# One low part in eight of a value stage, made by GpSimd between its row gathers

**Profiler page.** One profiled execution on the slowest core, in us unless ns is written; L12 is line 12 of the kernel. 1 busy time (PEld: TensorE's weight loads), 2 busy tenths in 40 slices (PEclk: granted clock), 3 DMA queues, 4 the chain that ended last, 5 costly groups with the idle time before them and its releaser, 6 DMA issues.

```text
span 2826.8 us, 39850 instructions
## 1 busy us (share of the span) xinstructions
PE 2300.4 (81%) x14809; PEld 2090.0 (74%) x14809; DVE 2102.3 (74%) x2823; ACT 1260.8 (45%) x1885; POOL 719.5 (25%) x394
## 2 busy tenths in 40 slices
PE   7999999999999999999999000013379999999998
PEld 6999999999999888898899000013368877877876
DVE  6785456666645755754569999999966898999995
ACT  4555544444444443543453000259944433444443
POOL 0000000000000100010003886888841234333340
PEclk9999999999999999999999555555589999999999
DMA  7444565544565566554459997999837999999994
GB/s 209 149 149 127 173 185 169 153 149 148 182 188 173 167 191 187 187 177 142 141 188 358 387 397 287 394 384 395 339 125 264 387 393 404 422 422 421 422 414 171
DMA packets 325177, 729.38 MB, mean 258 GB/s; under 512 B 23256, under 2 KB 265136, under 8 KB 267072
## 3 DMA queue, kind: packets, MB, share of 16 engines
q1 hardware_dynamic: 277648, 386.18, 41.2%
q0 software_dynamic: 46912, 340.81, 30.3%
q10 hardware_dynamic: 496, 0.84, 0.1%
HBM read 725.66 MB, written 2.10 MB: 257 GB/s over the span
## 4 chain that ended last, share of the span: by engine, by line
PE 60%; DVE 24%; DMA 9%; issue 4%; ACT 1%; SPq 1%; POOL 0%; DVEq 0%; ACTq 0%; POOLq 0%
PE bank L399 32%; DVE b_u_ring L2056 13%; PE bank L1613 10%; PE bank L422 8%; DMA b_late_row<-in_peer_v,b_idx_all 6%; PE bank L423 4%; DMA b_late_row<-in_peer_u,b_idx_all 4%; DVE b_v_lo L2105 2%; DVE b_late_sum L2130 1%; PE bank L1398 1%; DVE b_w_both L381 1%; PE bank L1283 1%; DVE b_late_row L2121 1%; PE bank L1484 1%; SPq L656 1%
## 5 line engine op out<-in xcount | busy, mean ns | idle before, releaser
L381 DVE TENSOR_TENSOR b_w_both<-b_raw,b_w_both 128x1024 fp32r<-128x1024 f32 x464 | 569.5, 1245 | 464.1 <-ACT b_w_both L376 462.8
L376 ACT ACTIVATE b_w_both<-b_raw 128x1024 fp32r<-128x1024 f32 x464 | 485.2, 1058 | 592.6 <-PE bank L399 398.4
L399 PE MATMUL bank<-b_act_both,b_w_both 128*128 128x256 f32 x4224 | 516.7, 284 | 7.9 <-DVE b_w_both L381 7.9
L399 PEld LDWEIGHTS bank<-b_act_both,b_w_both 128*128 128x128 f32 x4224 | 510.6, 192 | 10.8 <-DVE b_w_both L381 5.8
L748 POOL DMA_INDIRECT b_u_ring<-in_peer_u,b_idx_all x192 | 435.2, 2267 | 144.1 <-DVE b_dots L2056 64.8
L1180 ACT ACTIVATE b_v_hi<-b_v_raw 128x1024 fp32r<-128x1024 f32 x256 | 271.8, 1062 | 418.1 <-PE bank L1613 331.9
L2056 DVE CUSTOM_DVE_ANT_0 b_u_ring<-b_u_ring,b_xnN 128x2048 f32<-128x2048 f32 x192 | 437.2, 2282 | 0.0
L399 PE MATMUL bank<-b_att_both,b_w_both 128*128 128x256 f32 x3072 | 375.2, 284 | 0.0
L399 PEld LDWEIGHTS bank<-b_att_both,b_w_both 128*128 128x128 f32 x3072 | 371.8, 193 | 0.6 <-issue 0.3
L2105 DVE TENSOR_TENSOR b_v_lo<-b_v_raw,b_v_hi 128x1024 fp32r<-128x1024 f32 x256 | 308.4, 1221 | 77.5 <-ACT b_v_hi L1180 77.4
L1613 PE MATMUL bank<-b_v_hi,b_e_hi 128*128 128x512 f32 x1024 | 317.3, 391 | 1.7 <-DVE b_e_lo L2110 1.7
(11 more groups left out here) (331 smaller groups left out, 2785.7 us busy)
## 6 DMA issues: line engine op xcount, KB each, us to landing
b_v_raw<-in_peer_v SPq DMA_DIRECT2D x128, 1024.0 KB
b_raw<-in_w_in SPq DMA_DIRECT2D x208, 512.0 KB, 4.3
b_raw<-in_w_proj_dsa SPq DMA_DIRECT2D x32, 512.0 KB, 3.5
b_raw<-in_w_proj_gla SPq DMA_DIRECT2D x32, 512.0 KB, 3.5
b_raw<-in_w_xk SPq DMA_DIRECT2D x32, 512.0 KB, 4.5
b_raw<-in_w_out SPq DMA_DIRECT2D x32, 512.0 KB, 4.4
b_raw<-in_w_xv SPq DMA_DIRECT2D x32, 512.0 KB, 4.5
b_raw<-in_w_xq SPq DMA_DIRECT2D x32, 512.0 KB, 3.7
```

What stands on the lines that cost most here:

```text
L376: act.activation(w_hi[:, q], raw[:, UQ * c + q], ACT.Copy).then_inc(w_high, 1)
L381: dve.tensor_tensor(w_lo[:, q], raw[:, UQ * c + q], w_hi[:, q].bitcast(F32), ALU.subtract).then_inc(w_split, 1)
L399: mm = pe.matmul(proj[c][:, n], lhs, rhs, start=(q == 0 and n == 0 and k == 0 and t == 0), stop=(q == UQ - 1 and k == UK - 1 and t == 2), ...
```

**Timings so far.**

| what | before |
|---|---|
| median of 3 runs | 2832.49 us (2828.37 to 2844.78) |
| the profiled execution, time and span | 2828.54 us, span 2826.8 us |
| busy over the span | TensorE 81%, VectorE 74%, ScalarE 45%, GpSimd 25% |
| low parts, VectorE, 256 | 308.4 us busy, 1221 ns each |
| high parts, ScalarE, 256 | 271.8 us busy, 1062 ns each |
| late rows, GpSimd's issues, 128 | 212.6 us busy, 1627 and 1695 ns each |
| late rows, VectorE: dot products and sums | 146.4 and 147.9 us busy, 2287 and 2348 ns each |
| 2300 to 2400 us: busy TensorE, VectorE, GpSimd | 93.65, 90.38, 39.06 us of 100; DMA share 0.99, 403 GB/s |
| 2500 to 2600 us: the same | 99.30, 96.26, 37.09 us of 100; DMA share 1.01, 422 GB/s |

**Computes.**

```python
def block(args):
    xb, eb, gb = args
    act = jax.nn.gelu(jnp.einsum('td,tkd->tk', xb, u_tab[eb]))
    return jnp.einsum('tk,tkd->td', gb * act, v_tab[eb])
...
h = h + peer_ffn(rms_norm(h, norm_ffn_g[l]), peer_wq[l], peer_sub_keys[l], peer_u[l], peer_v[l])
return rms_norm(h, norm_final_g)
```

**Patch.** Of every eight steps, the sixth (n % 8 = 5) gets its low part from GpSimd instead of VectorE, counted by a semaphore of its own. GpSimd's program now interleaves: before the low part of step n come all rows whose buffer is freed in a step before n.

```diff
+PER_ROUND = 2 * PER_BATCH
+LOW_BY_POOL_AT = 5
...
+    def lows(n):
+        by_pool = (n + PER_ROUND - LOW_BY_POOL_AT) // PER_ROUND
+        return n + 1 - by_pool, by_pool
+
+    def lows_made(eng, n):
+        by_vector, by_pool = lows(n)
+        eng.wait_ge(sem("v_split"), by_vector)
+        wait(eng, sem("v_split_pool"), by_pool)
+
+    def make_low(eng, n, done):
+        eng.tensor_tensor(v_lo[n % 4], raw_half(n), v_hi[:, n % 2].bitcast(F32), ALU.subtract).then_inc(sem(done), 1)
...  gpsimd
+        def low_by_pool(n):
+            pool.wait_ge(sem("v_high"), n + 1)
+            pool.wait_ge(sem("v_used"), n - 3)
+            make_low(pool, n, "v_split_pool")
+
+        step_of = {m: n for n in range(STEPS) for m in late_at(n)}
+        asked = 0
+        for n in range(LOW_BY_POOL_AT, STEPS, PER_ROUND):
+            while asked < LATE_ROWS and (step_of[max(asked - row_back[asked], 0)] if asked not in ROWS_GROW and asked >= 2
+                                         else max(step_of[asked] - 6, 0)) < n:
+                late_row_in(asked)
+                asked += 1
+            low_by_pool(n)
...  scalar, value_high
-                act.wait_ge(sem("v_split"), n - 1)
+                lows_made(act, n - 2)
...  tensor, values
-                        pe.wait_ge(sem("v_split"), b * 4 * BATCH + n + 1)
+                        if n == LOW_BY_POOL_AT:
+                            pe.wait_ge(sem("v_split_pool"), b + 1)
+                        else:
+                            pe.wait_ge(sem("v_split"), b * (PER_ROUND - 1) + lows(n)[0])
...  vector
-            value_low(n)
+            if n % PER_ROUND != LOW_BY_POOL_AT:
+                value_low(n)
```

More of the change, by code:

```diff
@@ L689, in _ @@
             elif j >= 3:
-                sp.wait_ge(sem("v_split"), 2 * (j - tile_back[j]) + 2)
+                lows_made(sp, 2 * (j - tile_back[j]) + 1)
             where, count = landed(v_landed, tile_place, j)
             sp.dma_start(v_raw[tile_place[j]], v_rows[j * P:(j + 1) * P]).then_inc(where, 16)
-        sp.wait_ge(sem("v_split"), 2 * NKEYS)
+        lows_made(sp, 2 * NKEYS - 1)
         sp.dma_start(gfin, a["norm_final_g"].partition_broadcast(P)).then_inc(sem("final_gain_landed"), 16)
@@ L767, in _, with late_row_in @@
         pool_cols()
-        pool.wait_ge(sem("e_split"), 8)
-        for m in range(LATE_ROWS):
+        def late_row_in(m):
             g, kind, k = LATE[m // (2 * PTOP)], m // PTOP % 2, m % PTOP
+            if m == 0:
+                pool.wait_ge(sem("e_split"), 8)
             if m in ROWS_GROW:
@@ L779, in _ @@
                                     ).then_inc(where, 16)
+        def low_by_pool(n):
[10 more added lines that the diff above has]
+            low_by_pool(n)
+        assert asked == LATE_ROWS
     @block.scalar
@@ L2104, in value_low @@
                 dve.wait_ge(sem("v_used"), n - 3)
-            dve.tensor_tensor(v_lo[n % 4], raw_half(n), v_hi[:, n % 2].bitcast(F32), ALU.subtract).then_inc(sem("v_split"), 1)
+            make_low(dve, n, "v_split")
         def weights_low(b):
```

**Estimate beforehand.** TensorE was taken as nearly the bound in the value stage. New waits of 20 to 40 us less 12 credited gave net 8 to 28, likeliest 15: 2847 us predicted, between 2824 and 2872.

**Effect.** Slower: a run takes 1.3% more time than it did.

| what | before | after |
|---|---|---|
| median | 2833.1 us (2828.37 to 2844.78, 6 runs) | 2869.24 us (2861.32 to 2875.6, 6 runs) |
| ratio to before, 95% interval | | 1.0128 (1.0103 to 1.0153) |
| the profiled execution, time and span | 2828.54, 2826.8 us | 2866.83, 2865.1 us |
| value stage, first matmul to the start of the last | 2088.7 to 2814.6: 725.9 us | 2097.3 to 2852.9: 755.6 us |

The kernel became 36 us slower. The traces put 30 us of it into the value stage itself.

A forecast was written before the change was run, and what follows sets the result against it.

The forecast's parts named there:

- The forecast's own sum: Value stage: 20 to 40 us of new TensorE waits, 12 of the old 16 us credited: net 8 to 28 us.
- TensorE is nearly the bound, and its 16 us of waits are all there is to win: Value stage: 256 half tiles at 2.72 us cost TensorE 697 us; its 16.0 us waiting for VectorE caps the gain.
- The change takes 39 us off VectorE: Value stage: 32 of 256 subtractions, 1.22 us each, leave VectorE; GpSimd makes them at 2.4 to 3.4 us, some 93 us.
- The low part comes too late behind a row's issue, 18 times, 20 to 40 us: GpSimd's in-order queue: a freed row goes first, making some 18 low parts 1.1 to 2.2 us late for TensorE.
- 12 of the 16 us come back as VectorE catches up: Value stage: where TensorE waits, VectorE catches up, so 12 of TensorE's old 16 us of waits are credited.

**Why the prediction was right in its direction and too small.**

The kernel was forecast 15 us slower, 2847 us in a range of 2824 to 2872, and came out 36 us slower, 2869 us. The main cause of the outcome is a cost that the forecast didn't have: while GpSimd subtracts, VectorE's instructions that read two tiles stand still, so that the low parts which it still makes for TensorE come later. With a subtraction of the same shape on GpSimd that nobody waited for, the kernel took 2853.9 us; with none at all, 2830.7. That is 23 us for the standing still alone, and TensorE's waits for VectorE doubled with it, from 12.0 to 24.5 us. The second cause is the one that was forecast, the wait for a late low part: with fills in place of the subtraction, which leave VectorE alone and keep order and waits, the kernel took 2847.0 us, 16 us above the run with none. 23 and 16 make 39; from 2830.7 to the changed kernel's 2869.2 it is 38.6. The two are prices in this order and not independent: with the low part ahead of the row's issue, the subtraction cost only 12 us over the fills (2850.1 against 2838.2). With the low part ahead of the row and fills in place of the subtraction, so with both causes taken away, the kernel took 2838.2 us, ratio 1.0013 (0.9994 to 1.0033).

That 2869 lies in the stated range is luck. The forecast's own sum allowed 8 to 28 us, so at most 2861; the range was drawn wider, but no term in it stood for the blocking.

Point by point:

- *TensorE is nearly the bound, and its 16 us of waits are all there is to win.* Borne out as an upper limit: with the eighth low part made by nobody the time was 2830.7 us, ratio 0.999 (0.9974 to 1.0005).
- *The change takes 39 us off VectorE.* This step failed. The 32 instructions left, but those that stayed grew by 53 us: the mean of a low part from 1221 to 1398 ns, with single ones up to 4.1 us in place of 1.22. The subtraction was priced on GpSimd alone, at 2.4 to 3.4 us, and VectorE's own price was taken as fixed. The trace of the kernel before already showed otherwise, beside an earlier subtraction of the same shape on GpSimd (min/median/max ns of a line, then start us, us):

```profile
L381 DVE TENSOR_TENSOR b_w_both<-b_raw,b_w_both x464: 1206/1226/3422, 35.3 to 1537.1; 128x1024 fp32r<-128x1024 f32 x155
1204.57 3.40 POOL L505 TENSOR_TENSOR b_att_both<-b_scr,b_att_both 128x1024 fp32r<-128x1024 f32 x1
1205.63 3.42 DVE L381 TENSOR_TENSOR b_w_both<-b_raw,b_w_both 128x1024 fp32r<-128x1024 f32 x1
```

  VectorE's subtraction took 3.42 us in place of 1.23 and ended 1.08 us after GpSimd's, as in the changed kernel. GpSimd's 3.40 us are of the same kind: it began while VectorE's subtraction before that one was under way, from 1203.55 to 1205.71 us.
- *The low part comes too late behind a row's issue, 18 times, 20 to 40 us.* Right in mechanism and in size: TensorE waited 24 times and 35.2 us for GpSimd, and with fills, which don't hold VectorE up, 21 times and 27.7 us. Putting the low part ahead of that row, with nothing else changed, cut these waits to 10.9 us and the time to 2850.1.
- *12 of the 16 us come back as VectorE catches up.* Right as an exchange for new waits: TensorE's waits for VectorE went from 16.0 to 2.9 us, and to 2.8 with the fills. With the fills that makes 30.5 us of waits against 16.0, and a time 14.5 us above the kernel before, against 15 forecast. So close a hit is luck within a range of 8 to 28, but it leaves the blocking as the missing term, 22 us more. The relief alone, without new waits, was worth only 2 us: with the low part left out TensorE still waited 12.0 us for VectorE, and VectorE waited 38 us for rows (26 us before) at the same 422 GB/s.

Counted from the run without the low part, the sum is 16 for the wait, 23 for the blocking, less 2 of relief: 37, against 36 measured.

The Trainium skill, *SBUF — State Buffer*, section *Who interferes with whom*, states the mechanism: VectorE and GpSimd have a pair of ports in common, held for a whole instruction, and a VectorE instruction with two SBUF inputs contends with a GpSimd instruction that reads SBUF and not with one that only writes it. The traces agree with both halves: 3.56 us for 1.22 beside a subtraction, 1.245 us at most beside fills. Priced from the two rows of before, at 2.2 us for each of 32 subtractions, VectorE stood to lose up to 70 us, an estimate, against the 39 us taken away; it lost 53.

**What to carry to other kernels.**

Work moved from VectorE to GpSimd is relief only while the two can run at once. A subtraction of two tiles that takes 1.22 us on one and 2.4 on the other costs VectorE up to 2.9 us wherever they meet (4.10 in place of 1.22), so a VectorE that is 96% busy ends up busy for longer. The sign stands in a group's maximum and not in its median: 3422 against 1226 ns for such subtractions in the trace of the kernel before. And an engine that serves its queue in order needs the urgent piece ahead of the one that can wait: moving one row's issue behind the low part gave back 19 us of 36.

**What the runs showed of the hardware.**

- Where a VectorE instruction that reads two tiles and a GpSimd subtraction meet, one of them stands still until the other is done. A 0.68 us subtraction on VectorE took 2.83 us, and GpSimd's 2.4 us became 3.63 behind a sum that was under way. Dot products and sums with a per-row factor are held too (up to 4.4 and 4.5 us, with medians of 2.28 and 2.34).
- Who came first is not always plain from the starts: the low part at 2291.15 us started 0.10 us ahead of GpSimd's subtraction and was held for all of it, while GpSimd took 2.37 us, as it does undisturbed. One that started 0.64 us ahead, at 2314.90 us, was held as well (4.10 us), and one 0.73 us ahead, at 2485.73 us, was not (1.22 us).
- Fills of 128 x 1024 floats took 961 ns on GpSimd and held no low part up: the longest of VectorE's 224 was 1.245 us in that run.
- Behind a wait of 4.20 us TensorE's granted clock was 0.51 from 2590 to 2592 us, nearly all at its lower level (1.2 GHz), and two matmuls took 1.05 us in place of 0.62.
